# Experts of a routed MoE combined one by one in products of 64 rows, in place of pairs in products of 128 rows

## What was changed

Each expert's result is kept as the product left it, 128 partitions with an output half in each 64 (`ysb`, now in `d_pool`), and `combine` adds it with four products whose contraction is 64 rows, once for each expert, in place of `combine_pair`. The gate weights are therefore written twice and turned by four transposes in place of two; those move behind `turn_a`. `biases(1)` moves ahead of `turn_a`, and `biases(0)` from the step before `down` of the previous expert to the head of the pair. ScalarE stores an expert's result with one copy of 128x512 in place of two of 64x512. The down biases are loaded right behind the other biases, in two halves into `ysb`, which VectorE clears in the mixer; the experts' stage waits for all four loads.

```diff
-            pool.wait_ge(ev("mod_bc"), 12)
-            nc.gpsimd.memset(y_pair, 0.0).then_inc(ev("y_sb"), 1)
             pool.wait_ge(ev("y_sb"), 1)
-            small_load("b_down_loaded", y_pair[0:NE, :], b_down[0])
-            pool.wait_ge(ev("mbias_loaded"), 32)
-            pool.wait_ge(ev("b_down_loaded"), 16)
+            for half in range(2):
+                small_load("mbias_loaded", ysb[CAP * half:CAP * half + NE, :], b_down[0, :, 512 * half:512 * (half + 1)])
+            pool.wait_ge(ev("mbias_loaded"), 64)
...
-            def down_steps(count, u):
+            def down_steps(count):
                 turned_out(count)
                 act.wait_ge(chunks_used, used(11, count))
-                for half in range(2):
-                    nc.scalar.copy(y_pair[CAP * u:CAP * (u + 1), 512 * half:512 * (half + 1)],
-                                   B[2][CAP * half:CAP * (half + 1), :]).then_inc(ev("y_sb"), 1)
+                nc.scalar.copy(ysb, B[2]).then_inc(ev("y_sb"), 1)
...
+            V.memset(ysb, 0.0).then_inc(ev("y_sb"), 1)
...
-                V.tensor_tensor(Gt_pair, Ptok, gate[:, :, bass.ds(i * 2, 2)].unsqueeze(3).to_broadcast([P, 2, 2, CAP]),
-                                ALU.mult).then_inc(ev("Gt_ready"), 1)
...
                 for t in range(2):
                     ins = V.tensor_tensor(Gt[:, t], Ptok[:, t].unsqueeze(2).to_broadcast([P, 2, 2, CAP]),
                                           gate[:, t, bass.ds(i * 2, 2)].unsqueeze(2).unsqueeze(3).to_broadcast([P, 2, 2, CAP]), ALU.mult)
...
-            def combine_pair(i):
-
-                pe.wait_ge(ev("b_down_loaded"), 16)
-                pe.wait_ge(ev("y_sb"), i * 4 + 1)
-                pe.wait_ge(ev("gT_ready"), i + 1)
-                for t in range(2):
-                    for half in range(2):
-                        ins = mm(B[4 + 2 * t + half], gT_pair[:, P * t:P * (t + 1)], y_pair[:, 512 * half:512 * (half + 1)],
-                                 start=False, stop=False)
-                ins.then_inc(ev("combined"), 1)
...
+            pe.wait_ge(ev("mbias_loaded"), 64)
+            pe.wait_ge(ev("mod_out"), 10)
             def pair(i, group, u, first=None, second=None, between=None):
 
                 e = i * 2
+                pe.wait_ge(ev("pick_ready"), i + 1)
+                biases(0)
                 product(B[0], 0, lambda k: xe[:, k, 0, :], group, u, tokens=e + 1, halves_of=first, after=between)
                 product(B[1], 1, lambda k: xe[:, k, 0, :], group, u, halves_of=first)
-                combine_pair(i)
-                pe.wait_ge(ev("Gt_ready"), i + 2)
-                turn_pair_gates(B[3])
-                turn_a(e)
-                open_expert(i, 1)
+                combine(1, e + 1, i + 1)
+                pe.wait_ge(ev("gate_min"), e + 1)
+                pe.wait_ge(ev("up_clip"), e + 1)
+                biases(1)
+                turn_a(e)
+                pe.wait_ge(ev("Gt_ready"), i + 2)
+                turn_gates(B[3], (0, 1))
                 down(e, group, u, halves_of=first)
                 product(B[0], 0, lambda k: xe[:, k, 1, :], group, u + 1, halves_of=second)
                 product(B[1], 1, lambda k: xe[:, k, 1, :], group, u + 1, halves_of=second)
-                pe.wait_ge(ev("gT_ready"), i + 2)
+                combine(0, e + 2, i + 2)
                 pe.wait_ge(ev("Ptok_ready"), i + 2)
                 gather(0)
                 turn_a(e + 1)
-                open_expert(i + 1, 0)
                 down(e + 1, group, u + 1, halves_of=second)
                 pe.wait_ge(ev("xe_ready"), e + 3)
                 gather(1)
```

More of the change, by code:

```diff
@@ L235, in hybrid_layer @@
         ab = d_pool[:, 0:512]
-        y_pair = at_pool
-        ysb = at_pool[:, 0:512]
+        ysb = d_pool[:, 512:1024]
         xe = colsT[:, 0:1024].rearrange("p (k u s) -> p k u s", k=KT, u=2)
         gT = colsT[:, 1024:1536].rearrange("p (u t) -> p u t", u=2)
-        gT_pair = colsT[:, 1024:1280]
-        Gt_pair = colsT[:, 1536:1792].rearrange("p (t u s) -> p t u s", t=2, u=2)
-        first_gates = k_pool[:, 1536:1792].rearrange("p (t n) -> p t n", t=2)
+        first_gates = k_pool[:, 1536:1792].rearrange("p (t o s) -> p t o s", t=2, o=2)
         Gt = colsT[:, 1536:2048].rearrange("p (t u o s) -> p t u o s", t=2, u=2, o=2)
@@ L724, in _ @@
                 sigmoid_step(i * 2)
-                down_steps(i * 2, 0)
+                down_steps(i * 2)
                 sigmoid_step(i * 2 + 1)
                 tokens_out(i * 2 + 2, 0)
-                down_steps(i * 2 + 1, 1)
+                down_steps(i * 2 + 1)
                 tokens_out(i * 2 + 3, 1)
             sigmoid_step(NE - 2)
-            turned_out(NE - 2)
-            act.wait_ge(chunks_used, used(11, NE - 2))
-            nc.scalar.copy(ysb, B[2]).then_inc(ev("y_sb"), 1)
+            down_steps(NE - 2)
             sigmoid_step(NE - 1)
@@ L1088, in weigh @@
                 dve.wait_ge(ev("gT_ps"), i + 1)
-                V.tensor_tensor(Gt_pair, Ptok, gate[:, :, bass.ds(i * 2, 2)].unsqueeze(3).to_broadcast([P, 2, 2, CAP]),
-                                ALU.mult).then_inc(ev("Gt_ready"), 1)
-            def weigh_halves(i):
-                dve.wait_ge(ev("Ptok_ready"), i + 1)
-                dve.wait_ge(ev("gT_ps"), i + 1)
                 for t in range(2):
@@ L1119, in gates_out @@
                 dve.wait_ge(ev("gT_ps"), i + 2)
-                V.tensor_copy(gT_pair, B[3][:, 0:256]).then_inc(ev("gT_ready"), 1)
-            def gate_halves_out(i):
-                dve.wait_ge(ev("gT_ps"), i + 2)
                 V.tensor_copy(gT.rearrange("p u t -> p (u t)"), B[3]).then_inc(ev("gT_ready"), 1)
@@ L1134, in residual_step @@
             def residual_step():
-                dve.wait_ge(ev("combined"), PAIRS + 1)
+                dve.wait_ge(ev("combined"), NE)
                 for q in range(4):
                     cols = slice(512 * (q % 2), 512 * (q % 2 + 1))
-                    buf = d_pool[:, 512 * (q % 2):512 * (q % 2 + 1)]
+                    buf = at_pool[:, 512 * (q % 2):512 * (q % 2 + 1)]
                     ch.step(V.tensor_tensor(buf, B[4 + q], g2[:, cols], ALU.mult))
@@ L1150, in _ @@
             dve.wait_ge(ev("gate_ready"), 1)
-            V.tensor_copy(first_gates[:, :, 0:NE], gate[:, :, 0:NE]).then_inc(ev("Gt_ready"), 1)
+            for o in range(2):
+                ins = V.tensor_copy(first_gates[:, :, o, 0:NE], gate[:, :, 0:NE])
+            ins.then_inc(ev("Gt_ready"), 1)
             dve.wait_ge(ev("gT_ps"), 1)
-            V.tensor_copy(gT_pair, B[2][:, 0:256]).then_inc(ev("gT_ready"), 1)
+            V.tensor_copy(gT[:, 1, :], B[2][:, 0:256]).then_inc(ev("gT_ready"), 1)
             dve.wait_ge(ev("pos_ps"), 1)
@@ L1176, in _ @@
             gate_step(NE - 2)
-            weigh_halves(PAIRS - 1)
+            weigh(PAIRS - 1)
             glu_step(NE - 2)
             up_step(NE - 2)
-            gate_halves_out(PAIRS - 1)
+            gates_out(PAIRS - 1)
             gate_step(NE - 1)
@@ L1581, in turn_gates @@
                 ins.then_inc(ev("gT_ps"), 1)
-            def turn_pair_gates(bank, gates=Gt_pair.rearrange("p t u s -> p t (u s)")):
-                for t in range(2):
-                    ins = tr(bank[:, P * t:P * (t + 1)], gates[:, t], ident)
-                ins.then_inc(ev("gT_ps"), 1)
             def biases(u):
@@ L1685, in route_rest @@
                     pe.wait_ge(ev("Gt_ready"), 1)
-                    turn_pair_gates(B[2], first_gates)
+                    for t in range(2):
+                        ins = tr(B[2][:, P * t:P * (t + 1)], first_gates[:, t].rearrange("p o s -> p (o s)"), ident)
+                    ins.then_inc(ev("gT_ps"), 1)
                 elif r == 2:
@@ L1728, in pair @@
                 gather(1)
[L1730 to L1733, removed]
             pair(0, 0, 0, 0, 1, between=route_rest)
@@ L1741, in _ @@
             e = NE - 2
+            pe.wait_ge(ev("pick_ready"), i + 1)
+            biases(0)
             product(B[0], 0, lambda k: xe[:, k, 0, :], NE // 4 - 1, 2, tokens=e + 1)
             product(B[1], 1, lambda k: xe[:, k, 0, :], NE // 4 - 1, 2)
-            combine_pair(i)
+            combine(1, e + 1, i + 1)
+            pe.wait_ge(ev("gate_min"), e + 1)
+            pe.wait_ge(ev("up_clip"), e + 1)
+            biases(1)
+            turn_a(e)
             pe.wait_ge(ev("Gt_ready"), i + 2)
             turn_gates(B[3], (0, 1))
-            turn_a(e)
-            open_expert(i, 1)
             down(e, NE // 4 - 1, 2)
             product(B[0], 0, lambda k: xe[:, k, 1, :], NE // 4 - 1, 3, halves_of=NE - 1, each_half=True)
-            combine(0, i * 4 + 2, i + 2, last=True)
+            combine(0, e + 2, i + 2, last=True)
             product(B[1], 1, lambda k: xe[:, k, 1, :], NE // 4 - 1, 3, after=residual_between, halves_of=NE - 1, each_half=True)
```

## What the kernel has to compute

```python
def swiglu_expert(xb, wg, bg, wu, bu, wd, bd):          # xb: tokens of one expert x 1024
    gate = jnp.minimum(xb @ wg + bg, SWIGLU_LIMIT)      # wg, wu, wd: 1024 x 1024, f32
    up = jnp.clip(xb @ wu + bu, -SWIGLU_LIMIT, SWIGLU_LIMIT)
    glu = gate * jax.nn.sigmoid(SWIGLU_ALPHA * gate)
    return ((up + 1.0) * glu) @ wd + bd

# x (256 x 1024) = x + g2 * sum over the four chosen experts of gate_weight * swiglu_expert(...)
```

## The kernel as it stood

| | before |
|---|---|
| median of 3 runs | 1165.09 us |
| the profiled execution, its own time | 1163.71 us |
| its span in the trace | 1161.9 us |
| PE busy | 1077.4 us (93%) |
| DVE, ACT, POOL busy | 220.9, 179.6, 20.8 us |
| HBM read, mean rate over the span | 452.45 MB, 391 GB/s |
| granted TensorE clock | 0.996 |

### One profiled run, no edit

How to read it: one execution, slowest core, us unless ns; L and a number is a source line. 1 busy time by engine, 2 the same in 40 slices (tenths; PEclk the granted TensorE clock), 3 DMA queues, 4 the chain that set the end, 5 groups by cost and what they waited for, 6 DMA issues and landing times.

```text
span 1161.9 us, 12795 instructions
## 1 busy us (share of the span) xinstructions
PE 1077.4 (93%) x5316; PEld 469.2 (40%) x5316; DVE 220.9 (19%) x427; ACT 179.6 (15%) x317; POOL 20.8 (2%) x41
## 2 busy tenths in 40 slices
PE   7899999999999999999999999999999999999996
PEld 2688855444343443333333333333333333333332
DVE  1445551610111111111010101111111111111113
ACT  1222430312010111010101010101010101010101
POOL 0400000100000000000000000000000000000000
PEclk9999999999999999999999999999999999999999
DMA  9996478889999999999999999999999999999994
GB/s 318 344 360 221 136 288 350 301 310 431 427 428 426 430 426 429 428 429 428 429 429 428 429 427 429 428 429 429 428 429 428 430 428 429 427 429 425 429 420 183
DMA packets 54724, 454.60 MB, mean 391 GB/s; under 512 B 5183, under 2 KB 18515, under 8 KB 27814
## 3 DMA queue, kind: packets, MB, share of 16 engines
q1 hardware_dynamic: 51648, 446.46, 93.2%
q0 software_dynamic: 1968, 6.07, 1.5%
q10 hardware_dynamic: 1078, 1.65, 0.6%
HBM read 452.45 MB, written 1.70 MB: 391 GB/s over the span
## 4 chain that ended last, share of the span: by engine, by line
PE 58%; DMA 38%; DVE 1%; SPq 1%; ACT 1%; issue 0%; DVEq 0%; ACTq 0%
DMA ring<-in_w_up 33%; PE bank L1612 33%; PE bank L1564 5%; PE bank L1315 4%; DMA ring<-in_w_gate 3%; PE bank L1318 3%; PE bank L1466 2%; DMA ring<-in_w_mod 2%; PE bank L1593 2%; PE sums L1635 2%; PE bank L1668 1%; SPq L365 1%; PE bank L1256 1%; PE bank L1340 1%; PE sums L1274 0%; PE sums L1267 0%
## 5 line engine op out<-in xcount | busy, mean ns | idle before, releaser
L1612 PE MATMUL bank<-ring,colsT 128*64 128x512 f32 x2048 | 461.8, 596 | 59.1 <-DMA ring<-in_w_up 55.9
L1612 PEld LDWEIGHTS bank<-ring,colsT 128*64 128x64 f32 x2048 | 141.5, 137 | 361.5 <-issue 249.6
L1612 PE MATMUL bank<-ring,k_pool 128*64 128x512 f32 x1024 | 226.8, 595 | 0.7 <-ACT k_pool L712 0.7
L1612 PEld LDWEIGHTS bank<-ring,k_pool 128*64 128x64 f32 x1024 | 70.7, 137 | 153.9 <-issue 132.8
L1103 DVE TENSOR_SCALAR k_pool<-bank 128x512 f32<-128x512 f32 x32 | 22.1, 692 | 495.0 <-PE bank L1612 494.9
L1564 PEld LDWEIGHTS bank<-keyT,rows 128*128 128x128 f32 x512 | 59.6, 191 | 26.0 <-issue 25.1
L718 ACT COPY at_pool<-bank 64x512 f32<-64x512 f32 x60 | 34.8, 580 | 224.3 <-PE bank L1612 223.6
L1564 PE MATMUL bank<-keyT,rows 128*128 128x128 f32 x512 | 65.7, 281 | 0.0
L1112 DVE TENSOR_SCALAR k_pool<-bank 128x512 f32<-128x512 f32 x32 | 22.1, 691 | 216.8 <-PE bank L1612 216.8
L1635 PE MATMUL sums<-at_pool,colsT 128*128 128x512 f32 x128 | 59.2, 605 | 0.0
L708 ACT ACTIVATE k_pool<-k_pool 128x512 f32<-128x512 f32 x32 | 20.1, 630 | 204.5 <-DVE k_pool L1103 204.5
(11 more groups left out here) (312 smaller groups left out, 494.0 us busy)
## 6 DMA issues: line engine op xcount, KB each, us to landing
ring<-in_w_gate SPq DMA_DIRECT2D x58, 2048.0 KB, 32.7
ring<-in_w_up SPq DMA_DIRECT2D x58, 2048.0 KB, 34.3
ring<-in_w_down SPq DMA_DIRECT2D x58, 2048.0 KB, 35.4
ring<-in_w_mod SPq DMA_DIRECT2D x24, 1024.0 KB, 10.7
ring<-in_w_in SPq DMA_DIRECT2D x13, 1024.0 KB, 12.7
ring<-in_w_gate SPq DMA_DIRECT2D x12, 1024.0 KB, 12.7
ring<-in_w_up SPq DMA_DIRECT2D x12, 1024.0 KB, 6.4
ring<-in_w_down SPq DMA_DIRECT2D x12, 1024.0 KB, 10.8
```

Of the source, the lines that this page charges most:

```text
L1612: ins = mm(bank[CAP * h:CAP * (h + 1), :], lhsT(2 * r + kk), w[:, kk, 512 * h:512 * (h + 1)], start=m == 2 and r == 0 and kk == 0, stop=r ...
```

## On the chip

The edit hardly moved the run time (-0.17%).

| | before | after |
|---|---|---|
| median | 1164.2 us (17 runs) | 1162.15 us (17 runs, 1160.85 to 1163.69) |
| after / before | | 0.9983, 95% interval 0.9976 to 0.9990 |
| span of the profiled execution | 1161.9 us | 1160.3 us |
| PE busy | 1077.4 us | 1082.0 us |
| ACT busy | 179.6 us | 162.3 us |

The kernel is 2.0 us faster (1164.2 x 0.0017; interval 1.2 to 2.8 us), although TensorE is busy 4.6 us longer. These are the page's groups after the change; the products of 64 rows (L1601) stand where those of 128 rows (L1635) stood, and L712 is now the one store of an expert's result.

What follows compares the result with a forecast made beforehand. The prediction took the load of the weights to bound the experts' stage, with PE setting the time only at its beginning and end. About 1.25 us and 1.4 us saved there, together 2.6 us, gave 1162.5 us, range 1161.0 to 1164.6.

Steps and rivals of the forecast that it cites:

- the pairs between are bound by the weights: Experts' stage between its beginning and end: the load of the weights sets the time, PE has 5 us to spare.
- the second combine and the bare copy: Other expert of a pair: they add 2 us and 0.7 us, which fits into PE's 5 us to spare.
- the beginning counts although TensorE does not wait for weights there: First expert, up to down product: ring full, DMA share 0.59, so a saving moves all loads forward; about 1.25 us.
- everything behind the last wait counts: From the last wait for weights, at 1105.88 us, PE runs almost without a stop; 1.4 us saved at the end.
- The price of the uncovered copy: Ahead of the down product: with the bias product moved, ScalarE's copy of the turned activation leaves PE idle 0.68 us.
- the four gate transposes disappear in that gap: Four gate transposes, 0.60 us, now lie in PE's idle gap during ScalarE's copy; gone at their old place.
- The size of the combine: Between up and down product: 128 rows take 3.70 us, 64 rows 1.99, so 1.7 us less.
- The ways to a slower kernel: First pairs' DMA queue starves or first expert waits for down biases: 3 to 4 us lost, 1166.5 us; slower 0.08.
- The sum: Whole kernel: about 1.25 us at the beginning and 1.4 us at the end, together 2.6 us, giving 1162.5 us.
- its most likely outcome: Whole kernel: faster by over 0.2%, chance 0.53.
- the one that had 0.39: Whole kernel: time within 0.2% of before, chance 0.39.

## Looking back

### Why the prediction was right, and which of its terms were off

**The main cause.** The kernel became 2.0 us faster (0.9983, interval 0.9976 to 0.9990) because the combine that stands between an expert's up and down product got shorter, 3.54 us before and 1.91 us after from its start to the next step's, in the two places where TensorE sets the time: the first pair of experts, where the ring of weights (16 slots that loads fill and products free) is full and the DMA queue runs dry, and the last pair, after the last wait for the up weights. The experts' stage is measured here from its first bias product to the start of the last combine, in one trace of each kernel. With the 64-row combine (and the stores and transposes that belong to it) in the old order of steps, the stage took 919.16 us against 921.77 before. The new order alone, with the 128-row combine, made it longer, 922.85 us, and with both it is 919.65. So the combine brings 2.6 us, and the reordering that came with it gives 0.5 of them back (under the old combine it costs 1.1).

**That the pairs between are bound by the weights: right.** The prediction said that TensorE has 5 us to spare in each and that nothing done there counts. Products of zeros in the twelve pairs of the loop, 43.6 us of work in all, made the stage 0.32 us longer. The DMA rate was 427 to 429 GB/s in every long window between 330 and 920 us, before and after the change and with this added work. The Trainium skill, page "DMA: Bandwidth & Descriptors", section "Measured (HBM→SBUF, 128 partitions, SWDGE, issued from GpSimd)", has 425 GB/s for a load of 16 MB with the neighbouring core idle; the trace agrees, with 428, though its loads are of 2 MB and issued by SyncE. With that room in the loop PE can be busy 4.6 us longer while the kernel is faster. Only in the last pair was it close: from the start of its gate product to its combine TensorE took 16.98 us before the change, of which some 2.9 us were waits for weights, and 14.21 us after it, with about 0.2 us of waits left, because the second combine and the bare copy of the pair before it had used up the rest.

**That the beginning counts although TensorE does not wait for weights there, nor for 200 us to come: right.** The prediction said that the ring is full there, so that a saving between the first expert's up and down products moves all later loads forward. Each us in that gap is a us in which no slot comes free: the first load behind it was issued 0.99 us earlier after the change, counted from the stage's start. Products of zeros in this gap alone, 3.6 us of work, made the stage 3.66 us longer, and the DMA engines missed 5.2 us from 254 to 264 us in place of 1.3. The prediction had 1.25 us saved here. The gap shrank by 0.99 us (5.35 to 4.36), and the last wait for the up weights ended 1.18 us earlier.

**That everything behind the last wait counts: right, but not to the full.** The prediction let the saving in the last pair, between its first expert's up and down products, reach the end in full. 3.6 us of zero products in this gap alone cost 3.37 us. The prediction had 1.4 us saved. The gap shrank by 1.21 us (5.57 to 4.36), of which 0.94 arrived at the end: TensorE now reaches the last expert's gate product so early that it waits 0.26 us for its last MB (7.30 us in place of 7.04). This is the step that the prediction lacked. It took the weights behind the last visible wait as being there in any case. With the old order put back under the 64-row combine, the gap got another 0.36 us shorter and the time from the combine to the end only 0.10, which is the same limit once more.

**The price of the uncovered copy: mis-sized.** With the bias product moved away, nothing covers ScalarE's copy of the turned activation. The prediction took 0.68 us for this, the idle time of PE in front of the last down product. That is counted from the modelled end of the transposes. From the start of the activation's transposes (`turn_a`) to the start of the down product it is 1.43 us after the change (253.15 to 254.58), in which ScalarE's copy takes 0.59; with a bias product in between, in the old order, the same way lasts 0.57 + 1.02 = 1.59 us, and 1.02 of it is work that had to be done anyway. So the uncovered copy costs 1.43 - 0.57 = 0.86 us. It was right that the four gate transposes disappear in that gap: 0.24 us of idle time is left beside them. The first gap is then 1.63 (combine) + 0.22 (two transposes gone) - 0.86 = 0.99 us shorter, as measured.

**The size of the combine: right.** Predicted 1.7 us less, measured 1.63 (start to start). Both forms have eight records of some 0.6 us each (605 and 615 ns on the mean); the time falls because two products on different 64 rows of the array run side by side: in the last pair the records of 64 rows start two at a time, 7 ns apart, two every 0.43 us, where those of 128 rows start singly, 0.43 us apart. The Trainium skill, page "TensorEngine Tiling (Array Packing)", section "Theoretical Speedup", has up to 2x for a small dimension of at most 64; the trace agrees, with 3.54 / 1.91 = 1.85.

**The ways to a slower kernel: neither came.** The prediction feared that the added steps would starve the DMA queue in the first pairs too, or that the first expert would wait for the down biases. After 264 us the DMA share is 1.00 or more in the first pairs as well, although the second expert of a pair has a combine more. And the wait for all four bias loads costs nothing: from the first product of the input projection to the first bias product it is 189.3 us in all seven traces, with the old loads and with the new.

**The sum.** Predicted 2.6 us saved and 1162.5 us; measured 2.1 us in the stage, 2.0 us between the medians, and 1162.15 us for the kernel. The two gaps gave 0.99 + 1.21 = 2.20 us in place of 2.65: 0.36 us of the shortfall is the copy, twice 0.18 us too low, and the rest mostly the combine. Then 0.27 us was lost to the last expert's wait, and 0.19 us came on top up to the last pair, unexplained. That the time itself came out only 0.35 us from the forecast is partly luck: the forecast started from 1165.09 us, the median of 3 runs, and over 17 runs the kernel before takes 1164.2 us; 2.6 us less than that would be 1161.6. At 0.17% the gain lies just under the 0.2% above which the prediction had its most likely outcome (0.53), in the one that had 0.39.

What the traces leave open: the last wait for weights moved by 1.18 us where the first gap had moved by 0.99; and the kernel with the zero products in the first pair showed 3.66 us in its trace but only 2.1 us by the ratios of its runs. No kernel was traced twice, so that how far such a stage time differs between executions of one kernel isn't known.

### What to carry to other kernels

In a kernel that streams weights through a ring, don't ask only where the engine waits for weights: a gap of TensorE cost about its full length here where the DMA share fell under one in the 10 us behind it, 200 us ahead of the first visible wait before the change and 280 us ahead of it after, and next to nothing in the loop, where the share stayed at one. Behind the last wait check the landing times of what is still to come before the whole of a saving is counted. And a step between a transpose and the product that needs it covers the copy from PSUM; moving the bias product of 1.02 us out of that place uncovered 0.86 us here, and made the stage 0.5 us longer.

### What the runs showed of the hardware that was not expected

The seven traces of this case (one of each kernel) differ most in their first 40 us. In them the first product of the input projection started between 39.15 and 43.61 us (40.23 before, 41.07 after the change), with 0.9 to 3.2 us of waits for the modulation weights ahead of it; from there to the first bias product of the experts it was 189.28 to 189.31 us in each. That the spread of one kernel's runs comes from there as well is likely, but not shown. A change of 2 us is therefore read from the distance between two events inside the traces, where two kernels with the same steps up to the last pair differed by 0.06 us, and only confirmed by the medians, which needed 17 runs for an interval of 1.6 us.
